# Tile 0 of the first expert gather moved ahead of tile 1's pick, with its rounded values and remainders on GpSimd

### Which function is being tuned?

```python
h = h + merged @ w_out[layer]
h = h + hierarchical_moe(rmsnorm(h, norm_ffn_w[layer]), ...)

def hierarchical_moe(u, w_grp, b_grp, w_rtr, b_rtr, w_gate, w_up, w_down):
    xt = u.reshape(-1, D)
    grp_probs = softmax(xt @ w_grp + b_grp)            # 4 groups, top 1
    exp_logits = xt @ w_rtr + b_rtr                    # 8 experts in a group, top 2
    ...
    for gi in range(N_EXPERT_GROUPS):
        hdn = silu(einsum('nd,edf->nef', xt, w_gate[gi])) * einsum('nd,edf->nef', xt, w_up[gi])
        hdn = hdn * comb[:, gi, :, None]
        y = y + einsum('nef,efd->nd', hdn, w_down[gi])
```

### What was edited?

GpSimd computes `xhi` and `xlo` of tile 0 for the first three parts (three scalings, three rounding copies, three subtractions of 128x256); ScalarE and VectorE keep the last part of tile 0 and all of tile 1. VectorE reads the logits of tile 1 and makes tile 0's slots before it picks for tile 1. TensorE does tile 0's products of three parts, and only then tile 1's counting and the second residual seed. The products of the last part stand in the middle of gate 0. The reciprocal for tile 0 stands before the last sum of tile 1.

```diff
-            for i in range(TT):
+            for i, cols in ((0, slice(3 * D // PARTS, D)), (1, slice(0, D))):
                 act.wait_ge(S("rinv"), i + 1)
-                nc.scalar.activation(xhi[:, i, :], xn[:, i, :], ACT.Copy, scale=rs[:, i, 1:2]).then_inc(S("xhi"), 1)
+                nc.scalar.activation(xhi[:, i, cols], xn[:, i, cols], ACT.Copy, scale=rs[:, i, 1:2]).then_inc(S("xhi"), 1)
...
+            pool.wait_ge(S("rinv"), 1)
+            for part in range(PARTS - 1):
+                cols = slice(part * D // PARTS, (part + 1) * D // PARTS)
+                chain(nc.gpsimd.tensor_tensor(scaled[:, cols], xn[:, 0, cols], rs[:, 0, 1:2].to_broadcast([P, D // PARTS]), ALU.mult))
+                chain(nc.gpsimd.tensor_copy(xhi[:, 0, cols], scaled[:, cols]))
+            pool.wait_ge(S("turned"), 2 * KT)
+            for part in range(PARTS - 1):
+                cols = slice(part * D // PARTS, (part + 1) * D // PARTS)
+                nc.gpsimd.tensor_tensor(xlo[:, 0, cols], scaled[:, cols], xhi[:, 0, cols].bitcast(F32), ALU.subtract).then_inc(S("xlo_side"), 1)
...
                 for half in range(2):
+                    if i and half:
+                        inverse_rms(0)
                     dve.wait_ge(S("outproj"), i * (1 + half) + 1)
...
+            read_logits(0)
             pick(0)
             inverse_rms(1)
+            read_logits(1)
+            first_slots(0)
             pick(1)
-            first_slots(0)
             first_slots(1)
-            for cols in (slice(0, 3 * D // PARTS), slice(3 * D // PARTS, D)):
-                for i in range(TT):
-                    lows(i, cols)
+            lows(1, front)
+            lows(0, rest)
+            lows(1, rest)
...
                     bring(0, 1)
+                    weigh()
                     bring(0, 3)
-                    weigh()
...
             place(0)
             seed(0)
+            pe.wait_ge(S("logits_read"), TT)
+            pe.wait_ge(S("hot"), 1)
+            pe.wait_ge(S("xlo_side"), PARTS - 1)
+            for x in (xhi, xlo):
+                for part in range(PARTS - 1):
+                    first_products(x, part, 0)
+            place(1)
             seed(1)
-            place(1)
...
                 def gather_first():
-                    for t in range(TT):
-                        pe.wait_ge(S("hot"), t + 1)
-                        pe.wait_ge(S("xhi"), t + 1)
-                        for part in range(PARTS - 1):
-                            products(xhi, part, t)
...
+                    pe.wait_ge(S("hot"), TT)
+                    pe.wait_ge(S("xhi"), TT)
+                    for part in range(PARTS - 1):
+                        first_products(xhi, part, 1)
+                    pe.wait_ge(S("xlo"), 1)
+                    for part in range(PARTS - 1):
+                        first_products(xlo, part, 1).then_inc(S("gathered"), 1)
...
                     for kt in range(KT):
+                        if first and c == 0 and kt == KT // 2:
+                            gather_last_part()
```

More of the change, by code:

```diff
@@ L647, in build_block @@
         wslot = lay_bench([2])
+        scaled = bench[:, KT * WIDE + TT * 18 * 32 + D:KT * WIDE + TT * 18 * 32 + D + 3 * D // PARTS]
         x2T = merged
@@ L1600, in _, with inverse_rms @@
                     V.scalar_tensor_tensor(merged[:, ch, :], thA[:, d, :], halfs[:, ch:ch + 1], merged[:, ch, :], ALU.mult, ALU.add).then_inc(S("mixed"), 1)
+            def inverse_rms(i):
+                dve.wait_ge(S("rms"), 4 + i)
+                V.reciprocal(rs[:, i, 1:2], rs[:, i, 22:23]).then_inc(S("rinv"), 1)
+                dve.wait_ge(S("rinv"), i + 1)
             for i in range(TT):
@@ L1615, in both @@
                 dve.wait_ge(S("dve_chain"), counts["dve_chain"])
[L1617 to L1623, removed]
             chain(V.memset(rt[:, :, 1, 0:8], NEG))
@@ L1632, in _, with read_logits @@
             dve.wait_ge(S("rout_land"), ROUT)
-            def pick(i):
-                def row(a):
-                    return rt[:, i, a, :]
+            def read_logits(i):
                 dve.wait_ge(S("logits"), i + 1)
@@ L1643, in pick, with row @@
                 dve.wait_ge(S("logits_read"), i + 1)
+            def pick(i):
+                def row(a):
+                    return rt[:, i, a, :]
                 chain(V.max(row(2)[:, 0:8], row(1)[:, 0:8]))
@@ L1668, in lows @@
                 V.scalar_tensor_tensor(xlo[:, i, cols], xn[:, i, cols], rs[:, i, 1:2], xhi[:, i, cols].bitcast(F32), ALU.mult, ALU.subtract).then_inc(S("xlo"), 1)
+            front, rest = slice(0, 3 * D // PARTS), slice(3 * D // PARTS, D)
+            read_logits(0)
             pick(0)
             inverse_rms(1)
+            read_logits(1)
+            first_slots(0)
             pick(1)
-            first_slots(0)
             first_slots(1)
-            for cols in (slice(0, 3 * D // PARTS), slice(3 * D // PARTS, D)):
-                for i in range(TT):
-                    lows(i, cols)
+            lows(1, front)
+            lows(0, rest)
+            lows(1, rest)
             def weigh():
@@ L2120, in seed, with first_products @@
                 T.matmul(pb[n], ident[:], x, start=False, stop=True, skip_group_check=True)
+            def first_products(x, part, t):
+                per = KT // PARTS
+                for k in range(per):
+                    ch = (part * per + k) * P
+                    ins = T.matmul(pb[FIRST_BANK[part]][:, k * WIDE:(k + 1) * WIDE], x[:, t, ch:ch + P], hot[:, t, :],
+                                   start=(k == 0 and t == 0 and x is xhi), stop=(t == TT - 1 and x is xlo), skip_group_check=True)
+                return ins
             place(0)
             seed(0)
+            pe.wait_ge(S("logits_read"), TT)
[5 more added lines that the diff above has]
+            place(1)
             seed(1)
-            place(1)
             def one_pass(ps):
@@ L2155, in gather_first, with gather_last_part @@
                 def gather_first():
[L2157 to L2165, removed]
+                    pe.wait_ge(S("hot"), TT)
[5 more added lines that the diff above has]
+                        first_products(xlo, part, 1).then_inc(S("gathered"), 1)
+                def gather_last_part():
                     for t in range(TT):
-                        pe.wait_ge(S("hot"), t + 1)
-                        pe.wait_ge(S("xhi"), t + 1)
-                        for part in range(PARTS - 1):
-                            products(xhi, part, t)
+                        first_products(xhi, PARTS - 1, t)
                     for t in range(TT):
[L2173 to L2177, removed]
-                    for t in range(TT):
[L2179 to L2182, removed]
+                        pe.wait_ge(S("xlo"), 2 + t)
+                        ins = first_products(xlo, PARTS - 1, t)
                     ins.then_inc(S("gathered"), 1)
```

### What does the profiler show before the change?

One profiled execution on the slowest core, in us unless ns is written; L12 is line 12 of the kernel. 1 busy time (PEld: TensorE's weight loads), 2 busy tenths in 40 slices (PEclk: granted clock), 3 DMA queues, 4 the chain that ended last, 5 costly groups with the idle time before them and its releaser, 6 DMA issues.

```text
span 770.4 us, 16167 instructions
## 1 busy us (share of the span) xinstructions
PE 750.6 (97%) x6544; PEld 538.9 (70%) x6544; DVE 323.0 (42%) x795; ACT 311.6 (40%) x632; POOL 124.9 (16%) x209
## 2 busy tenths in 40 slices
PE   8999999999999999999999999999999999998995
PEld 8989989998999988755555555565555555455552
DVE  4895787678675855712211311221222113012112
ACT  6976678576684744712112121222112121111123
POOL 7473242225423640000000000000000000000000
PEclk9999999999999999999999999999999999999999
DMA  8537554554754479999999999999999999999993
GB/s 206 148 86 194 149 145 131 138 151 111 191 140 125 153 241 327 374 407 421 427 424 430 426 428 427 429 424 428 425 428 427 427 429 424 430 426 428 422 415 127
DMA packets 83265, 240.56 MB, mean 312 GB/s; under 512 B 7281, under 2 KB 65762, under 8 KB 69746
## 3 DMA queue, kind: packets, MB, share of 16 engines
q1 hardware_dynamic: 82882, 238.67, 81.4%
q10 hardware_dynamic: 304, 0.79, 0.4%
HBM read 238.40 MB, written 1.05 MB: 311 GB/s over the span
## 4 chain that ended last, share of the span: by engine, by line
PE 83%; DMA 11%; DVE 3%; issue 2%; ACT 1%; SPq 0%; DVEq 0%
PE banks L2218 24%; PE banks L1863 22%; PE banks L2276 12%; DMA ring<-in_expert_w_up_dram 10%; PE banks L2142 3%; PE banks L2231 3%; PE banks L2060 3%; PE banks L1983 1%; PE banks L1996 1%; PE banks L2252 1%; PE banks L2044 1%; PE banks L2000 1%; PE banks L1987 1%; DMA room<-in_w_in_dram 1%; PE banks L2021 1%
## 5 line engine op out<-in xcount | busy, mean ns | idle before, releaser
L2218 PE MATMUL banks<-ring,bench 128*64 128x256 f32 x2016 | 235.6, 388 | 5.1 <-DMA ring<-in_expert_w_up_dram 3.6
L2218 PEld LDWEIGHTS banks<-ring,bench 128*64 128x64 f32 x2016 | 144.5, 134 | 102.6 <-issue 19.5
L1863 PE MATMUL banks<-rounded 128*128 128x256 f32 (+2 forms) x1320 | 193.5, 293 | 0.4 <-DVE room L1481 0.4
L1863 PEld LDWEIGHTS banks<-rounded 128*128 128x128 f32 x1320 | 168.0, 188 | 3.7 <-issue 0.6
L1762 DVE TENSOR_TENSOR bench<-banks,bench 128x256 f32<-128x256 f32 x32 | 13.6, 424 | 254.3 <-PE banks L2218 182.7
L2276 PE MATMUL banks<-ring,bench 128*64 128x512 f32 x512 | 116.9, 598 | 0.3 <-ACT bench L1144 0.3
L1155 ACT ACTIVATE ysb<-banks 64x512 f32<-64x512 f32 x63 | 37.3, 592 | 150.3 <-PE banks L2276 149.5
L2276 PEld LDWEIGHTS banks<-ring,bench 128*64 128x64 f32 x512 | 33.9, 136 | 62.8 <-issue 60.2
L923 ACT ACTIVATE rounded<-room 128x1024 fp32r<-128x1024 f32 x64 | 67.4, 1054 | 22.1 <-PE banks L1863 15.0
L1144 ACT ACTIVATE bench<-banks 128x256 f32<-128x256 f32 x32 | 12.3, 385 | 142.8 <-PE banks L2252 142.8
L1381 DVE TENSOR_TENSOR rounded<-room,rounded 128x1024 fp32r<-128x1024 f32 x49 | 62.4, 1273 | 15.2 <-ACT rounded L923 14.2
(11 more groups left out here) (317 smaller groups left out, 876.4 us busy)
## 6 DMA issues: line engine op xcount, KB each, us to landing
ring<-in_expert_w_down_dram SPq DMA_DIRECT2D x27, 2048.0 KB, 24.8
ring<-in_expert_w_up_dram SPq DMA_DIRECT2D x25, 2048.0 KB, 26.9
ring<-in_expert_w_gate_dram SPq DMA_DIRECT2D x24, 2048.0 KB, 25.9
room<-in_w_in_dram SPq DMA_DIRECT2D x56, 512.0 KB, 4.0
ring<-in_expert_w_gate_dram SPq DMA_DIRECT2D x10, 1024.0 KB, 9.8
ring<-in_expert_w_up_dram SPq DMA_DIRECT2D x8, 1024.0 KB, 10.4
ring<-in_expert_w_up_dram SPq DMA_DIRECT2D x12, 512.0 KB, 6.5
ring<-in_expert_w_down_dram SPq DMA_DIRECT2D x6, 1024.0 KB, 8.7
```

The lines of the kernel that those rows point to most:

```text
L1863: ins = T.matmul(o, a, b[:, k, lo_at:L], start=(k == 0 and n == 0), stop=(k == KT - 1 and n == 2))
L2218: ins = T.matmul(pb[5 + c][half * 64:half * 64 + SLOTS, 0:256], xgT[:, q % ROOMS, kt, j * SLOTS:(j + 1) * SLOTS], ws[kt // 4][:, kt % 4, h ...
```

### What were the times without the change?

| what | before |
|---|---|
| time of the profiled execution | 772.13 us |
| its span | 770.4 us |
| busy PE / DVE / ACT / POOL | 750.6 / 323.0 / 311.6 / 124.9 us |
| granted TensorE clock over the span | 0.998 |
| DMA, 310 to 316 us | 381 GB/s |
| DMA, 322 to 328 us | 306 GB/s |
| DMA, 400 to 500 us and 500 to 700 us | 427 GB/s |
| GpSimd TENSOR_TENSOR 128x256 | 767 ns mean |
| VectorE picks of tile 0 and of tile 1 | end 315.00 us and 317.70 us |

### What happened to the run time?

Run time stayed within half a per cent, up by 0.19%.

The changed kernel takes 774.28 us (median of 14 runs, 772.85 to 775.56); the kernel before took 772.44 us in the same series (14 runs, 772.25 to 774.21). The ratio is 1.0019, with a 95% interval from 1.0013 to 1.0026: the change costs 1.0 to 2.0 us. The profiled execution took 774.64 us with a span of 772.9 us.

A forecast was written before the change was run, and what follows sets the result against it. Weight transfers at 427 GB/s to 700 us were taken to set the end. Their 1.6 us gap would shrink by about 0.6 us (one load 1.0 us earlier, the next 0.4 late), giving 771.7 us, 770.8 to 772.7 in 8 cases of 10.

The forecast's parts named there:

- only the gap after the first half of gate 0 counts: Weight transfers, 324 to 327 us: the change is worth only what it takes from their 1.6 us gap.
- TensorE's time alone counts for nothing: From about 327 us on: weight transfers at 427 GB/s set the end, so TensorE's time by itself does not count.
- a load of 1 MB at 2.5 us: Weight load released by the first half of gate 0: issued 1.0 us earlier, it is through in 2.5 us.
- the trade: Loads at gate 0: one issued 1.0 us earlier, the following late by some 0.4 us; gap shrinks by about 0.6 us.
- the end of gate 0: Gate 0 with the last part inside: ends at 326.8 us, 0.2 later than the 326.60 of before.
- 0.35 had been allowed: Ahead of gate 0: TensorE waits some 0.35 us for ScalarE to bring part 0.
- the early products: Gather: tile 0's twelve products, 1.64 us, move into TensorE's idle time, against delays to tile 1's pick and second seed.
- GpSimd as a brake of 1.5 us: Gather: GpSimd's operations stretch beside VectorE, holding tile 1's counting by 1.5 us; time 773.5 us, no separate chance given.
- the 767 ns reckoned from: GpSimd's chain from 309.5 us: six operations of 0.77 us each and three copies, ending near 316 us.

### Why was the prediction wrong?

The prediction was 771.7 us, a gain of 0.7 us; the change costs 1.0 to 2.0 us. The main cause: the eight products of the gather's last part (its last 256 columns), put in the middle of gate 0 (the gate matmuls of the first expert), make gate 0 end later, in a stretch where the transfers have no reserve and each weight load is let go by a step of TensorE. With nothing but that move the kernel took 774.50 us against 772.83 (1.0 to 2.6 us slower); with all of the change except that move it took 772.55 against the same 772.83 (no difference).

- **The step that failed: only the gap after the first half of gate 0 counts, and TensorE's time alone counts for nothing.** The prediction saw the transfers run dry from 324 to 327 us, weighed only the load that ends this gap and the one behind it, and took the transfers as the limit from there on. It put a load of 1 MB at 2.5 us; the one that ends the gap landed 4.8 us after its issue before the change and 7.2 us after. And for the next 20 us the transfers are not yet the limit. With 1.7 us of idle matmuls in gate 0, behind the point that releases that load, the kernel took 774.79 us (1.6 to 3.5 us slower), and the shortfall was spread out to 345 us: 211, 350, 401 and 351 GB/s in four windows from 324 us, against 252, 374, 422 and 423 before. The same matmuls in the gate of expert 9, at 446 us, changed nothing (772.52 against 772.64 us). So TensorE's time counts at 325 us, about one for one, and no longer at 446; where between the two it stops was not tried, only that the shortfall in the traces ends near 345 us. A load of 2 MB at 449 us landed 15.7 us after its issue, with some 11 us of other loads ahead of it (an estimate at 427 GB/s), which a delay of 1.7 us does not use up.
- **A load issued earlier did not pay for a later one.** With the last part alone inside gate 0, the load that ends the gap came 0.27 us earlier, and the time was worse all the same: the next one came 1.0 us later. The prediction had the trade the right way round, the first load earlier and the second later, but counted it as a gain. What the earlier load is worth by itself was not tried.
- **A term mis-sized: the end of gate 0.** It was put at 326.8 us, 0.2 later than before; in the profiled execution it came at 328.2, where about 1.0 us is the half clock's (an estimate: 1.82 us later than before, counted from the first load, less the 0.82 that the two halves of the change make alone). With the last part alone moved it comes 1.0 us later than before. Before, ScalarE copied part 0 while TensorE did the last part's products; with these inside the gate, TensorE stood idle for 0.62 us ahead of it (0.35 had been allowed); the rest goes into the changes between gather and gate, which the prediction put at next to nothing. With half of the products ahead of the gate to cover the copy, the end was still 0.55 us late and the kernel 0.0 to 1.4 us slower.
- **What held: the early products bring little.** 1.64 us of tile 0's products go into idle time, but tile 0's slots delay tile 1's pick and the second seed stands behind tile 1's counting. The prediction put tile 1's products at 319.8 us; with the early products alone, the last part left ahead of gate 0, they started at 319.89, and gate 0 ended 0.2 us earlier than before.
- **What did not happen: GpSimd as a brake of 1.5 us.** The slower way that the prediction named, GpSimd holding up tile 1's counting, is not it: its last subtraction is done at 314.8 us, 1.3 us before tile 0's slots are started. One VectorE instruction of tile 0's pick took 0.41 us longer beside it; this is in the kernel with the early products alone too, which lost nothing.
- **The half clock is not needed for the loss.** In the profiled execution TensorE ran at half its clock from 315.4 to 318.8 us, and tile 1's counting came 1.1 us later, counted from the first load, than in the kernel with the early products alone (4.29 us against 3.20). But the kernel with the last part alone moved lost as much at a granted clock of 1.00. And 3.4 us at half take 1.7 of 773 us from the mean clock, so that it can't be over 0.998; four of the 14 timed runs of the changed kernel had 0.999, and took 772.95 to 775.56 us, two of them 774.3. What the half clock by itself costs the kernel is not shown.

Left open: why the transfers fall behind by as much as TensorE. The load that ends the gap landed 5.3 us after its issue in the kernel with the delay and 7.2 us in the changed one, 1.7 and 4.1 us after the next load had been issued, so the queue was not empty by then; the rate fell to 351 and 330 GB/s in later windows nevertheless. Whether some of the 16 DMA engines ran out of work sooner than others was not tried.

### What carries over to other kernels?

Where a queue of loads has run dry, ask who frees the buffers in the stage after it: in this kernel 1.7 us of extra work there cost 1.6 to 3.5 us, and the same work 120 us later nothing. The time from a load's issue to its landing, against what its bytes need, tells how much reserve the queue has; a busy transfer queue in the averages of a later stretch does not. Ask of each release behind the gap when it comes, not only of the first. And products that seem to be in the way may be covering another engine's copy: before they are moved, look at what ran under them.

### What did the runs show of the hardware?

TensorE's granted clock fell to 0.50 (1.2 GHz) from 315.4 to 318.8 us in the trace of the changed kernel, after a stretch of transposes and matmuls of 36 columns with short waits between them; in the trace of the kernel with the early products alone, with the same instructions in the same order up to there, it stayed at 1.00. Nor does it come in every execution of the changed kernel: four of its 14 runs had a mean clock of 0.999, too high for it.

While GpSimd subtracted (128x256, 725 ns each), one VectorE instruction with two inputs of 32 columns took 0.60 us instead of 0.19; this came at the same place in both traces that have GpSimd's part, and not in those without it. The Trainium skill, "GPSIMD Engine Reference", section 1 (Specifications), says that the two engines share their interfaces to SBUF and get in each other's way when VectorE's instruction has two SBUF inputs. The trace agrees for this instruction only: another with two inputs from SBUF, 0.2 us ahead of it beside the same subtractions, took its usual 0.19 us. No run here moved GpSimd's work to another time to test it. GpSimd itself was faster than the 767 ns reckoned from: 613 ns for a scaling of 128x256 and 398 ns for a rounding copy.
